# LayerNorm from accumulated row sums and ScalarE squares, in a two-block transformer kernel

## The diff under test

VectorE's residual sum also accumulates the row sum of each half (`accum_out`); a small operation turns the two into minus the mean. ScalarE squares the centred rows with accumulation and takes the logarithm and the exponential of the scaled sum; VectorE's `bn_stats` and `bn_aggr` are gone. In the LayerNorm behind the experts' scatter (`which == 2`) the sums of both tiles come first, then the scaling of both; in the one behind the mixer (`which == 1`) the tiles still take turns. The centred rows go to another buffer, since ScalarE reads X at that time. Three filler counts are lower: between the two tiles' transposes at the start of layer 1 (21 to 5), behind them (9 to 6), and ahead of the first tile's transposes at the start of the second block (47 to 32). ScalarE's copy `high_proj(2)` moves behind both tiles of the last LayerNorm, and VectorE's `low_proj(2)` behind `low_features`.

```diff
--- before.py
+++ after.py
@@ -396,6 +396,8 @@
         gel, lruH = LNB[:, 0, :].rearrange("p (a b) -> p a b", b=SEQ), LNB[:, 1, :].rearrange("p (a b) -> p a b", b=SEQ)
         qk_sq, qk_rstd = Arena(WB).take(4, 512), Arena(AC, 4 * 1024 + 4 * (SEQ + CONV - 1)).take(4, 512)
         square_out = WB[:, 0:D], WA[:, 0:D]
+        ln_square = WA[:, 0:D], AC[:, 0:D]
+        centred = [WA[:, (1 + t) * D:(2 + t) * D] for t in range(T)], [XT[:, 4 * t:4 * t + 4, :].rearrange("p k n -> p (k n)") for t in range(T)]
         stW = Arena(WA, 2 * UNIT).take(ST_H, 3 * P)
         stS = tb("decay").rearrange("p (h c) -> p h c", h=ST_GROUP)
         w_bd = sb("w_bd", [P, 2, 4, P])
@@ -409,7 +411,7 @@
         rin = {"swa": ar.take(T, 6), "mla": ar.take(T, 6)}
         sk_e = ar.take(T, 6)
         gmu, gvar, grs = ar.take(8), ar.take(8), ar.take(8)
-        st6, mv2, lrs = ar.take(T, 2 * 6), ar.take(T, 2), ar.take(T, 1)
+        row_sum, minus_mean, lrs = ar.take(T, 2), ar.take(T, 1), ar.take(T, 1)
         sc, bi, pr, gs = ar.take(32), ar.take(8, 4), ar.take(8, 6), ar.take(8)
         c1, c2 = ar.take(8, 4, 4), ar.take(8, 4, 4)
         g1, g2 = ar.take(2, 4, 4), ar.take(2, 4, 4)
@@ -485,8 +487,8 @@
         normed = {n: sem(f"{n}_normed") for n in ("swa", "mla")}
         gn_squared, gn_var, gn_logged, gn_rooted, ret_out = (sem(n) for n in (
             "gn_squared", "gn_var", "gn_logged", "gn_rooted", "ret_out"))
-        ln_var, ln_centred, ln_logged, ln_rooted, x1_ready = (sem(n) for n in (
-            "ln_var", "ln_centred", "ln_logged", "ln_rooted", "x1_ready"))
+        ln_mean, ln_squared, ln_centred, ln_logged, ln_rooted, x1_ready = (sem(n) for n in (
+            "ln_mean", "ln_squared", "ln_centred", "ln_logged", "ln_rooted", "x1_ready"))
         rows_high, rows_low, gsel_ready, sel_made, gates_ready, order_ready = (sem(n) for n in (
             "rows_high", "rows_low", "gsel_ready", "sel_made", "gates_ready", "order_ready"))
         gathered, silu_done, hid_high, y_high = (sem(n) for n in ("gathered", "silu_done", "hid_high", "y_high"))
@@ -520,7 +522,7 @@
         def spread(ap, axis, shape):
             return ap.unsqueeze(axis).to_broadcast(shape)
 
-        DVE_LINKS = 41
+        DVE_LINKS = 37
 
         def unit(m):
             return m + 1
@@ -818,11 +820,12 @@
 
             def deviations(l, which):
                 for t in range(T):
-                    if l == NL - 1 and which == 1 and t == 1:
-                        high_proj(2)
                     n = l * 2 * T + which * T + (t + 1)
-                    act.wait_ge(ln_var, n)
-                    nc.scalar.activation(lrs[:, t, :], mv2[:, t, 1:2], ACT.Ln, bias=tb("ln_eps")).then_inc(ln_logged, 1)
+                    act.wait_ge(ln_mean, n)
+                    nc.scalar.activation(ln_square[which], X[:, t, :], ACT.Square, bias=minus_mean[:, t, :],
+                                         accum_out=lrs[:, t, :]).then_inc(ln_squared, 1)
+                    act.wait_ge(ln_squared, n)
+                    nc.scalar.activation(lrs[:, t, :], lrs[:, t, :], ACT.Ln, bias=tb("ln_eps"), scale=1.0 / D).then_inc(ln_logged, 1)
                     act.wait_ge(ln_logged, n)
                     nc.scalar.activation(lrs[:, t, :], lrs[:, t, :], ACT.Exp, scale=-0.5).then_inc(ln_rooted, 1)
 
@@ -1000,6 +1003,8 @@
                 exp_and_ln()
                 slot_high(STEPS[-1][0])
                 deviations(l, 1)
+                if l == NL - 1:
+                    high_proj(2)
 
 
             link = Link(act, act_fin)
@@ -1268,7 +1273,7 @@
 
             pe.wait_ge(ident_in, 16)
             for l in range(NL):
-                transpose_rows("xT", X, l, x_ready, l * T, "lat0", (17, 21) if l else (8, 14))
+                transpose_rows("xT", X, l, x_ready, l * T, "lat0", (17, 5) if l else (8, 14))
 
                 def split_tile(dst, u, c0, ready=None):
 
@@ -1298,7 +1303,7 @@
                     split_tile(tile_of(job, 1), u, HD if job == "lat2" else P).then_inc(*made(job))
 
 
-                keep_warm("lat0", l, 9 if l else 20)
+                keep_warm("lat0", l, 6 if l else 20)
                 project(0, lambda n: read(f"xT{n}", l))
                 project(1)
                 project(2)
@@ -1623,7 +1628,7 @@
 
 
             l = NL
-            transpose_rows("n1T", xn, l, rms_rows, 0, "q0", (47, 2))
+            transpose_rows("n1T", xn, l, rms_rows, 0, "q0", (32, 2))
             keep_warm("q0", l, 4)
             def unit_ready(u):
                 pe.wait_ge(proj_low[u % 3], u // 3 + 1)
@@ -1770,28 +1775,38 @@
             v = nc.vector
 
             def layer_norm(l, link, which, jobs, loaded, done):
-
-                for t in range(T):
+                base = l * 4 + (which - 1) * T
+
+                def summed(t):
                     for half in range(2):
                         job = jobs[2 * t + half]
                         part = X[:, t, half * 512:(half + 1) * 512]
                         dve.wait_ge(*full(job, l))
-                        v.scalar_tensor_tensor(part, part, ALPHA, bank(job)[:, :], ALU.mult, ALU.add).then_inc(*took(job))
-                        dve.wait_ge(*read(job, l))
-                        ins = v.bn_stats(st6[:, t, half * 6:(half + 1) * 6], part)
-                    link(ins)
-                    v.memset(marks[:, 10 + T + t:11 + T + t], 0.0)
-                    v.bn_aggr(mv2[:, t, :], st6[:, t, :]).then_inc(ln_var, 1)
-                    n = l * 4 + (which - 1) * T + t + 1
-
+                        ins = v.scalar_tensor_tensor(part, part, ALPHA, bank(job)[:, :], ALU.mult, ALU.add,
+                                                     accum_out=row_sum[:, t, half:half + 1]).then_inc(*took(job))
+                    for half in range(2):
+                        dve.wait_ge(*read(jobs[2 * t + half], l))
+                    v.tensor_scalar(minus_mean[:, t, :], row_sum[:, t, 0:1], row_sum[:, t, 1:2], -1.0 / D, ALU.add, ALU.mult
+                                    ).then_inc(ln_mean, 1)
+
+                def scaled(t):
+                    n, c = base + t + 1, centred[which - 1][t]
                     dve.wait_ge(loaded, (l + 1) * 32)
-                    dve.wait_ge(ln_var, n)
-                    v.scalar_tensor_tensor(X[:, t, :], X[:, t, :], mv2[:, t, 0:1], LNB[:, 0, :], ALU.subtract, ALU.mult
-                                           ).then_inc(ln_centred, 1)
+                    dve.wait_ge(ln_mean, n)
+                    v.scalar_tensor_tensor(c, X[:, t, :], minus_mean[:, t, :], LNB[:, 0, :], ALU.add, ALU.mult).then_inc(ln_centred, 1)
                     dve.wait_ge(ln_centred, n)
                     dve.wait_ge(ln_rooted, n)
-                    v.scalar_tensor_tensor(X[:, t, :], X[:, t, :], lrs[:, t, 0:1], LNB[:, 1, :], ALU.mult, ALU.add
-                                           ).then_inc(done, 1)
+                    v.scalar_tensor_tensor(X[:, t, :], c, lrs[:, t, 0:1], LNB[:, 1, :], ALU.mult, ALU.add).then_inc(done, 1)
+
+                if which == 1:
+                    for t in range(T):
+                        summed(t)
+                        scaled(t)
+                else:
+                    for t in range(T):
+                        summed(t)
+                    for t in range(T):
+                        scaled(t)
 
             def softmax_scores(name, l, p1, p0, mask):
                 for n in range(3):
@@ -2098,8 +2113,8 @@
                     ins.then_inc(*took(f"{prefix}{n}"))
 
             scale_rows(0)
+            low_features("n1T", n1g, 0)
             low_proj(2)
-            low_features("n1T", n1g, 0)
 
             dve.wait_ge(sp_lam, 1)
             link(v.tensor_scalar(sp_s, sp_e, 2.0, None, ALU.add))
```

## What the kernel has to compute

```python
def layer_norm(x, g, b):
    mu = jnp.mean(x, -1, keepdims=True)
    var = jnp.mean(jnp.square(x - mu), -1, keepdims=True)
    return (x - mu) * lax.rsqrt(var + LN_EPS) * g + b

for l in range(DEPTH):                      # DEPTH = 2
    mix = concat([retention, window_attention, latent_attention]) @ w_out[l]   # all from x @ w_in[l]
    x = layer_norm(DEEPNORM_ALPHA * x + mix, ln1_g[l], ln1_b[l])
    ffn = grouped_moe(x, router_w, router_bias, exp_w_gate_up[l], exp_w_down[l])
    x = layer_norm(DEEPNORM_ALPHA * x + ffn, ln2_g[l], ln2_b[l])
# second block, one layer:
h = rms_norm(x, norm1_g); x = x + mixer(h, w_in_2, ...); x = x + mlp(rms_norm(x, norm2_g))
```

## The kernel as it stood

| | us |
|---|---|
| median of 3 executions | 1022.92 (1022.58 to 1024.99) |
| the profiled execution's time | 1025.02 |
| its span | 1023.0 |
| TensorE busy | 989.4 (97%) |
| VectorE busy | 548.6 (54%) |
| ScalarE busy | 444.6 (43%) |
| chain that ended last | TensorE 84%, VectorE 7%, ScalarE 3% |

### Its profile

The page is one execution under the profiler, slowest core; times in us unless marked ns, Lnnn a source line. Parts: engine busy times, 40 slices in busy tenths (PEclk is TensorE's granted clock), DMA queues, the critical chain, the costliest instruction groups (busy, mean ns, idle before and its releaser), DMA issues.

```text
span 1023.0 us, 14323 instructions
## 1 busy us (share of the span) xinstructions
PE 989.4 (97%) x5884; PEld 818.3 (80%) x5884; DVE 548.6 (54%) x728; ACT 444.6 (43%) x627; POOL 92.0 (9%) x75
## 2 busy tenths in 40 slices
PE   8999999999999999999999999999999999999998
PEld 8997659777778799975697776787999668999997
DVE  2105647533499351164574336995658637456544
ACT  3354314522487234343343226773478424343431
POOL 0380000000000024640000000000003100000000
PEclk9999998999999999999989999999999999999999
DMA  9910404767798548022067668984123524554531
GB/s 271 293 52 1 165 1 165 281 274 303 282 361 349 134 133 227 1 71 107 16 241 276 275 263 310 375 342 165 60 106 124 207 82 174 207 194 164 194 134 41
DMA packets 88824, 189.74 MB, mean 185 GB/s; under 512 B 24865, under 2 KB 55729, under 8 KB 80449
## 3 DMA queue, kind: packets, MB, share of 16 engines
q1 hardware_dynamic: 86976, 184.23, 49.7%
q0 software_dynamic: 1504, 2.73, 1.1%
q10 hardware_dynamic: 288, 1.99, 0.5%
HBM read 187.90 MB, written 1.05 MB: 185 GB/s over the span
## 4 chain that ended last, share of the span: by engine, by line
PE 84%; DVE 7%; ACT 3%; SPq 3%; DMA 1%; POOL 1%; issue 1%; DVEq 0%; ACTq 0%
PE bank L1167 70%; PE bank L1208 2%; PE bank L1535 2%; DVE BL L1937 2%; PE bank L1565 1%; DMA WE<-in_w_in 1%; SPq L599 1%; ACT BH L852 1%; POOL QL L702 1%; PE bank L1256 1%; DVE X L1789 1%; DVE small L1781 1%; DVE X L1793 1%; PE bank L1549 1%; DVE X L1779 1%
## 5 line engine op out<-in xcount | busy, mean ns | idle before, releaser
L1937 DVE TENSOR_TENSOR BL<-WE,BH 128x2048 fp32r<-128x2048 f32 x72 | 163.3, 2287 | 25.9 <-ACT BH L852 25.5
L852 ACT CAST BH<-WE 128x2048 fp32r<-128x2048 f32 x72 | 136.4, 1910 | 24.5 <-PE bank L1167 23.9
L1167 PE MATMUL bank<-BH,XSB 128*128 128x512 f32 x256 | 82.3, 391 | 3.3 <-DVE BL L1937 3.3
L1167 PE MATMUL bank<-BH,XSA 128*128 128x512 f32 x256 | 81.9, 391 | 2.8 <-DVE BL L1937 2.8
L702 POOL TENSOR_TENSOR QL<-WE,QH 128x2048 fp32r<-128x2048 f32 (+2 forms) x12 | 49.2, 4120 | 352.0 <-ACT QH L844 352.0
L1167 PE MATMUL bank<-WB,XT 128*128 128x512 f32 x160 | 70.4, 595 | 3.2 <-ACT XT L919 1.3
L1167 PE MATMUL bank<-XTH,WH 128*128 128x256 f32 x256 | 72.6, 284 | 0.8 <-DVE XTL L2096 0.8
L1167 PE MATMUL bank<-XTH,WL 128*128 128x256 f32 x256 | 72.4, 283 | 0.0
L1167 PE MATMUL bank<-XTL,WH 128*128 128x256 f32 x256 | 72.4, 283 | 0.0
L2034 DVE SCALAR_TENSOR_TENSOR XT<-XT,small,bank 128x256 f32<-128x256 f32 (+1 forms) x40 | 18.0, 451 | 91.2 <-ACT XT L966 91.1
L966 ACT ACTIVATE XT<-bank 128x256 f32<-128x256 f32 (+1 forms) x40 | 14.5, 364 | 119.9 <-PE bank L1167 119.9
(11 more groups left out here) (350 smaller groups left out, 2405.2 us busy)
## 6 DMA issues: line engine op xcount, KB each, us to landing
WE<-in_exp_w_gate_up SPq DMA_DIRECT2D x64, 1024.0 KB, 9.3
WE<-in_exp_w_down SPq DMA_DIRECT2D x32, 1024.0 KB, 9.7
WE<-in_w_up SPq DMA_DIRECT2D x16, 1024.0 KB, 5.3
WE<-in_w_down SPq DMA_DIRECT2D x16, 1024.0 KB, 6.0
WE<-in_w_in SPq DMA_DIRECT2D x7, 2048.0 KB, 8.5
WE<-in_w_in SPq DMA_DIRECT2D x8, 1024.0 KB, 8.2
WB<-in_w_out SPq DMA_DIRECT2D x2, 2560.0 KB, 9.8
WE<-in_w_in SPq DMA_DIRECT2D x12, 256.0 KB, 7.6
```

The lines of the kernel that those rows point to most:

```text
L852: nc.scalar.copy(BH[pair_of(b)][:, :], raw[b % N_RAW]).then_inc(blk_high[pair_of(b)], 1)
L1167: ins = nc.tensor.matmul(dst, lhsT, rhs, start=first and n == 0, stop=last and n == len(pairs) - 1)
L1937: v.tensor_tensor(BL[pair_of(b)][:, :], raw[b % N_RAW], BH[pair_of(b)][:, :].bitcast(F32), ALU.subtract).then_inc(blk_low[pair_of(b)], 1)
```

## Expected

TensorE bounds the span except around the four LayerNorms, where it waits for VectorE or runs fillers. Gains of 6.5, 3 and twice 0.7 us sum to 10.9, less about 1: 10 us expected, 1013 us predicted (1009.5 to 1017.5, 8 in 10).

## Measured

Change in run time: -0.97%.

The changed kernel took 1013.85 us (median of 4 runs, 1012.45 to 1014.8) against 1023.77 us of the kernel before beside it: ratio 0.9903, 95% interval 0.9886 to 0.992, so about 9.9 us or 1.0% faster. The profiled execution's span went from 1023.0 to 1012.8 us.

What follows compares the result with a forecast made beforehand.

Steps and rivals of the forecast that it cites:

- The start of layer 1: LayerNorm between the layers: second tile at 363.5 instead of 366.55, projection near 366.5 instead of 373.1; 6.5 us gained.
- the 6.43 us: LayerNorm between the layers, kernel before: 21 filler products (42 passes) follow the first tile's transposes and take 6.43 us.
- The start of the second block: Second LayerNorm behind the scatter: earlier last tile, weight copy now ahead, weight remainder off the path; 3 us gained.
- the earlier second tile: Second block's start: the LayerNorm's last tile comes 3 us earlier.
- a weight copy of 1.9 us: Second block's start: the 1.9 us copy now stands before the squares of the RMS norm, counted against the gain.
- a weight remainder of 2.28 us: Second block's start: the 2.28 us remainder leaves the path, counted as gain.
- The LayerNorms behind the mixer: Both stay interleaved, wait for ScalarE's squares, then queue behind its rounding; 0.7 us gained each.
- The allowance of 1 us for accumulating sums: VectorE's sums that also accumulate may cost about 1 us in all, an estimate taken off the gain.
- The way to a slower kernel: Fewer fillers halve TensorE's clock; two projection units per boundary at half speed, 11 us lost each, about 1034 us; slower 0.04.

## Afterwards

### Why the prediction was right

The forecast was 10 us less, and 9.9 us were measured. The main cause is shown: behind the two expert scatters the second tile's LayerNorm ends 2.8 us sooner, and the filler products that stood ahead of its transposes are cut to match. The stretch from the LayerNorm between the layers to the next one became 6.4 us shorter, the one from the last LayerNorm to the end 3.3 us; the two LayerNorms behind the mixer give 0.5 us together.

- **The start of layer 1: forecast 6.5 us, measured 6.4 us.** The forecast had the second tile about 3 us sooner, its transposes at once behind it, and the projection 3 us later, held by the rounding and the remainders of the features. From the LayerNorm's first sum the second tile is done after 8.49 us instead of 11.30 (2.8 us), and from there the projection starts after 2.95 us instead of 6.56 (3.6 us). What holds it is VectorE: a weight remainder of 2.29 us, which the forecast did not name, stands in its list ahead of the features' remainders, and ScalarE's rounding runs beside it. Runs with one of the two parts (the new LayerNorm, the new filler counts) confirm the sizes: with the new filler counts alone in the old kernel this stretch gained 3.6 us, with everything but the filler counts 3.3 us. Here the parts nearly add, 7.0 against 6.4 us.
- **Part of that gain is the clock.** With the old filler counts in the changed kernel the same 42 filler passes took 4.85 us at a granted clock of 1.00, against 6.43 us in the kernel before, where it was 0.50 for a time. So 1.6 us of the fillers' time in the kernel before was the low clock and not their number; the forecast took the 6.43 us as they stood.
- **The tile came sooner for two reasons, and each is needed.** With `bn_stats` and `bn_aggr` back on VectorE and all else changed, it was done 2.3 us later and the two stretches were 5.4 us longer; with each tile summed and scaled before the next it was done 1.4 us later and they were 6.6 us longer. In that order VectorE waits 0.55 us in each tile for ScalarE's squares, logarithm and exponential; with both sums first that time is filled with the other tile's work. At the second block about 0.9 and 1.7 us of these losses are a low clock behind TensorE's longer wait, and the costs overlap, so they must not be added up.
- **The start of the second block: forecast 3 us, measured 3.3 us, with two steps mis-sized that made up for each other.** The forecast counted 3 us for the earlier second tile, something against it for a weight copy of 1.9 us that now stands before the RMS norm's squares, and a weight remainder of 2.28 us that leaves the path, and came to 3 us again. With the old order of both put back, the projection started only 0.66 us later: nearly all of the remainder had run while TensorE transposed and ScalarE rounded. The copy cost nothing, for the rounding starts 11.8 us after the LayerNorm's first sum with it in either place. The rest, 2.6 us, is the earlier second tile: in the kernel before the rounding started after 14.4 us. Here the fillers did not add: the new counts alone cost 1.1 us, the changed kernel with the old counts still gained 1.3 us, and both together gave 3.3 us.
- **The LayerNorms behind the mixer: forecast 0.7 us each, measured 0.28 and 0.24 us.** The sign and the reason were right (the tiles still take turns, and ScalarE's queue follows), the size was not. In layer 0 the second tile is done 0.6 us sooner, but ScalarE's rounding of that tile starts at 157.59 us in the profile after and at 157.48 us in the one before; only VectorE's last remainder ends a little sooner, at 161.78 instead of 162.02 us. The stretches behind these LayerNorms vary with the granted clock from 210.1 to 213.2 us, but at the same clock the two kinds stay apart: at 0.94 in the first 30 us they took 210.46 to 210.49 us with the statistics on VectorE and 210.11 to 210.23 us with the squares on ScalarE, at 0.89 they took 211.54 and 211.26 to 211.37 us. That is 0.2 to 0.4 us, as measured.
- **The allowance of 1 us for accumulating sums was not needed.** Each accumulator read is 0.08 us, a sum takes 0.68 us with it as without, and successive sums follow at 0.60 us. That the total came out so close is in part luck: the allowance takes off what the two LayerNorms behind the mixer were given too much (1.4 us forecast, 0.5 measured).
- **The way to a slower kernel was real, but not taken.** The forecast named a clock that falls to half when there are too few fillers. With the new counts under the old, slow LayerNorm TensorE stood for 3.35 us, the granted clock was 0.50 (1.2 GHz), and eight transposes took 1.97 us instead of 1.16. Without any fillers both projections began at 0.50 and the kernel lost 3.6 us (1.7 and 2.4 us at the two places in the trace), not the 11 us for each place that the forecast named. In the changed kernel the waits at these two starts are at most 0.77 us, and the clock stays at 1.00. The Trainium skill states in "TensorE: Matmul & The Clock Gate", section "Part 1: The HAM clock gate (the "warmup" mystery)", that the level is one of two only, 1.2 or 2.4 GHz. The windows read here agree: they show 0.50, 1.00, or a value between where the clock changes within a window (0.81 between 1.00 and 0.50, with the old statistics).

### What to carry to other kernels

Filler products that keep TensorE's clock up are sized to a wait; when the wait gets shorter they become the wait, so count them again after each change of what they cover, and do not drop them altogether: too many cost 3.4 us here, none 3.6 us. A statistic that moves to another engine pays in full only if the first engine has other work for the time of the answer; with two tiles, sum both before scaling either. Before a step is booked as "off the path", look at what runs beside it: a weight remainder of 2.3 us was worth 0.7 us here, since it ran beside transposes and rounding.

### What the runs showed of the hardware

- The length of one wait does not say whether TensorE's clock falls. In the kernel before a wait of 2.15 us was followed, one microsecond later, by a granted clock of 0.50, while in the changed kernel with the old statistics a wait of 2.75 us at the same place was followed by 1.00. Timeline and window of the latter:

```profile
363.07 1.16 PE L1223 MATMUL bank<-tab,X 128*128 128x128 f32 x8 [2.75 <-DVE X L1796]
```

```profile
363.00:365.00 2.00, 1.93 (x17) 1.93 (x18) 1.96 (x3) 0.00 (x0) 0.00 (x0) 1.00 0.27 106
```

- A row sum from an operation that VectorE does anyway is almost free (0.08 us to read it out, which starts together with the next sum), where a pass of `bn_stats` over the same 512 elements took 0.69 us. On ScalarE a squaring pass over 1024 elements with accumulation took 1.15 us.
- The granted clock can differ between profiles where the kernels do the same work. Over the first 30 us behind the LayerNorms behind the mixer it was 0.89 in the changed kernel and 0.94 in the one that differs from it only at the second block's start; the stretches to the next LayerNorm took 211.3 and 210.1 to 210.2 us. What sets it there stays open.
